# Another order of the eight experts in a two-block model kernel: where the three narrow experts stand

## The edit

Only the list of ranks by turn changes. Before, the rows by turn are 96, 64, 96, 96, 64, 96, 96, 64; after it they are 96, 96, 64, 96, 96, 64, 96, 64. `NARROW` follows from the list, and with it which turns run the narrow forms. The number of turns of each kind, the loads, their sizes and the ring stay as they are.

```diff
@@ -54,7 +54,7 @@
 FIRST = 96
 NAMES = FIRST + 2 * P
 WIDE = 64
-RANKED = [0, 5, 1, 2, 6, 3, 4, 7]
+RANKED = [0, 1, 5, 2, 3, 6, 4, 7]
 NARROW = [s < NE - 3 for s in RANKED]
```

## The computation

```python
def _moe(h, w_router, w_gate, w_up, w_down):
    xf = h.reshape(T, D)
    logits = jnp.einsum('td,de->te', xf, w_router, preferred_element_type=F32)
    top_logits, top_idx = lax.top_k(logits, TOP_K)          # TOP_K = 2
    gates = jax.nn.softmax(top_logits, axis=-1)
    flat_e = top_idx.reshape(-1)
    ...
    xs = xf[tok_sorted]
    group_sizes = jnp.bincount(flat_e, length=N_EXPERTS).astype(jnp.int32)   # N_EXPERTS = 8
    hid = jax.nn.silu(lax.ragged_dot(xs, w_gate, group_sizes)) * lax.ragged_dot(xs, w_up, group_sizes)
    ys = lax.ragged_dot(hid, w_down, group_sizes)           # EXPERT_FF = 3584
    ys = ys * gates.reshape(-1)[order][:, None].astype(ys.dtype)
    out = jnp.zeros_like(xf).at[tok_sorted].add(ys)
    return out.reshape(B, S, D)
```

## Baseline

| | |
|---|---|
| time, median of 3 runs | 1714.08 us (1712.45 to 1718.51) |
| the profiled execution: own time, span | 1715.64 us, 1713.8 us |
| TensorE busy | 1680.0 us (98%) |
| VectorE, ScalarE, GpSimd busy | 487.8, 303.5, 307.6 us |
| bytes moved, mean rate | 484.86 MB, 283 GB/s |

### Its profile

How to read it: one execution, slowest core, us unless ns; L and a number is a source line. 1 busy time by engine, 2 the same in 40 slices (tenths; PEclk the granted TensorE clock), 3 DMA queues, 4 the chain that set the end, 5 groups by cost and what they waited for, 6 DMA issues and landing times.

```text
span 1713.8 us, 25506 instructions
## 1 busy us (share of the span) xinstructions
PE 1680.0 (98%) x10998; PEld 820.3 (48%) x10998; DVE 487.8 (28%) x901; ACT 303.5 (18%) x599; POOL 307.6 (18%) x315
## 2 busy tenths in 40 slices
PE   8999999999999999999999999999999999999996
PEld 4585654456644454556644333444443334444332
DVE  3633544234632246446331000110111001111011
ACT  1212230225411100343201010110110102001011
POOL 0213330054477830434000000000000000000000
PEclk9999999999999999999999999999999999999999
DMA  9742227445225452544759999999999999999996
GB/s 329 272 150 100 99 78 226 142 148 195 101 98 197 145 199 92 199 147 148 283 221 392 421 423 423 417 425 420 381 418 419 426 420 422 422 406 397 421 420 275
DMA packets 114019, 484.86 MB, mean 283 GB/s; under 512 B 15828, under 2 KB 24421, under 8 KB 89966
## 3 DMA queue, kind: packets, MB, share of 16 engines
q1 hardware_dynamic: 106544, 466.53, 68.6%
q0 software_dynamic: 3056, 10.88, 1.7%
q10 hardware_dynamic: 4302, 5.75, 1.0%
HBM read 477.08 MB, written 8.15 MB: 283 GB/s over the span
## 4 chain that ended last, share of the span: by engine, by line
PE 89%; DMA 8%; DVE 1%; issue 1%; ACT 0%; SPq 0%; POOL 0%; ACTq 0%; DVEq 0%; POOLq 0%
PE bank L3497 23%; PE bank L1467 17%; PE bank L1455 16%; PE bank L3561 8%; PE bank L3513 7%; PE bank L3571 4%; DMA ring<-in_moe_w_up 3%; DMA ring<-in_moe_w_down 2%; PE bank L593 2%; PE bank L1478 2%; PE bank L3529 2%; DMA shift_rows<-ring 1%; DMA ring<-shift_rows 1%; PE bank L2093 1%; PE bank L673 1%; PE bank L3409 1%
## 5 line engine op out<-in xcount | busy, mean ns | idle before, releaser
L3497 PE MATMUL bank<-ring,work 128*64 128x512 f32 x1400 | 397.7, 601 | 6.5 <-DMA ring<-in_moe_w_up 6.5
L1455 PE MATMUL bank<-ring,work 128*128 128x512 f32 (+3 forms) x816 | 332.1, 564 | 2.8 <-ACT work L1692 2.1
L1455 PEld LDWEIGHTS bank<-ring,work 128*128 128x128 f32 x816 | 151.8, 193 | 162.7 <-issue 145.3
L1467 PE MATMUL bank<-ring,work 128*128 128x512 f32 (+1 forms) x522 | 223.0, 580 | 0.0
L3497 PEld LDWEIGHTS bank<-ring,work 128*64 128x64 f32 x1400 | 125.0, 138 | 204.6 <-issue 203.8
L3497 PE MATMUL bank<-work 128*64 128x512 f32 x392 | 172.7, 594 | 0.0
L3561 PE MATMUL bank<-ring,work 128*64 128x512 f32 x704 | 156.8, 595 | 4.4 <-DMA ring<-in_moe_w_down 4.4
L1467 PEld LDWEIGHTS bank<-ring,work 128*128 128x128 f32 x522 | 98.1, 190 | 112.9 <-issue 111.2
L3655 POOL DMA_DIRECT2D expert_rows<-work x7 | 3.6, 521 | 762.7 <-DVE work L3717 603.3
L3513 PE MATMUL bank<-ring,work 128*32 128x256 f32 x1736 | 125.4, 380 | 0.0
L1539 POOL TENSOR_TENSOR ring<-ring 128x512 f32<-128x512 f32 (+1 forms) x76 | 95.3, 1285 | 28.1 <-PE bank L1478 17.6
(11 more groups left out here) (476 smaller groups left out, 1638.0 us busy)
## 6 DMA issues: line engine op xcount, KB each, us to landing
ring<-in_moe_w_down SPq DMA_DIRECT2D x43, 2048.0 KB, 17.7
ring<-in_moe_w_gate SPq DMA_DIRECT2D x26, 2048.0 KB, 20.8
ring<-in_moe_w_up SPq DMA_DIRECT2D x24, 2048.0 KB, 17.5
ring<-in_w_in SPq DMA_DIRECT2D x20, 2048.0 KB, 8.7
ring<-in_moe_w_up SPq DMA_DIRECT2D x25, 1536.0 KB, 10.9
ring<-in_moe_w_gate SPq DMA_DIRECT2D x23, 1536.0 KB, 13.4
work<-in_moe_w_down SPq DMA_DIRECT2D x12, 2048.0 KB, 16.0
work<-in_moe_w_up SPq DMA_DIRECT2D x8, 2048.0 KB, 22.0
```

What stands on the lines that cost most here:

```text
L1455: mm = pe.matmul(banks(j)[:, 0:width], x[:, k0 + kt, tt * P:(tt + 1) * P], w[:, kt, c0:c0 + width], start=first and n == 0, stop=last and ...
L1467: mm = pe.matmul(core.banks(j)[:, 0:width], left[:, k, :], right[:, k, :], start=(first and k == 0), stop=(k == tiles - 1), skip_group_che ...
L3497: mm = pe.matmul(out[rows, :], xgT[:, q * tiles + k, 0:64], w[n][:, k, cols], start=(q == 0 and k == 0), stop=last)
```

## Measured

About level: a run takes 0.50% more time than it did.

The changed kernel took 1723.95 us (median of 6 runs, 1721.19 to 1725.34), the kernel before 1714.50 us beside it (6 runs, 1712.45 to 1718.51). The ratio is 1.0050, with a 95% interval of 1.0039 to 1.0061: 9.45 us slower. The profiled execution took 1724.39 us, with a span of 1722.6 us against 1713.8 us before.

What follows compares the result with a forecast made beforehand. TensorE limits 96-row turns and the weight stream 64-row turns; the last loads pace the end, so stream time lost to a full ring counts. +12.8 - 4.2 = +8.6 us gives 1722.5 us, range 1717.5 to 1726.5.

Steps and rivals of the forecast that it cites:

- What bounds the stage: In each expert's turn: TensorE limits 96 rows (117.2 us against 104.4 us of loading), the stream limits 64 (about 83 us).
- The rate: Weight stream when undisturbed: 422 GB/s, so one expert's 44.04 MB take 104.4 us.
- The term of the second turn: Second turn, now 96 rows, starts with a full ring: the stream must idle 117.2 - 104.4 = 12.8 us.
- The term of the seventh turn: Seventh turn now starts from a dry ring and loses nothing: 4.2 us come back.
- The turn that refills the ring: Turns three to six repeat the former two to five, with the same 4.7 us of stream time lost.
- The waits: Last turn: the net +8.6 us shows as longer TensorE waits on weights, with about 13 us of lead on entry.
- The way to a time that is not slower: Ring not full after turn one; if that absorbs all 12.8 us, about 1710 us; chance of faster 0.03, within 0.3% 0.14.

## Afterwards

### Why the prediction was right

The cause of the 9.45 us is that the weight stream is held up in the second turn. Both turns at the front now have 96 rows, so the second one begins with a full ring of nine slots, and the stream can bring in only what TensorE uses: 376 GB/s instead of 422 over 117.2 us, 12.8 us lost. The end of the kernel is paced by the last loads, so these 12.8 us move it, less 4.2 us that the seventh turn no longer loses and plus 0.9 us that the fifth loses beyond what the fourth lost before.

Step by step:

- What bounds the stage: a turn of 96 rows was said to be bound by TensorE (117.2 us of products over 104.4 us of transfers), one of 64 rows by the stream (82 to 83 us of products). This held. With the second turn cut from 96 to 64 rows, some 35 us of products disappeared and the kernel took 1710.86 us, only 13.1 us less than the changed kernel, or about 10 us by the two ratios to the kernel before. The Trainium skill, "Perfetto Trace Analysis", section "Identifying the Most-Contended Engine", says that the busy share of the products is a poor measure of how close TensorE is to its limit. That limit was not measured here. What the runs do show is that TensorE was busy 98% of the span before the change, and that taking products away still gave back only the time that the stream had lost.
- The rate: 422 GB/s was read from undisturbed turns before, and every undisturbed turn behind the change shows 421 or 422. The Trainium skill, "HBM Reference", section "Specifications (TRN2)", gives about 425 GB/s for a core that streams alone, and the trace agrees within 1%.
- The term of the second turn: 12.8 us were forecast from the two durations, on the ground that the first turn ends with a full ring, and 12.8 us measured. The loads were issued in pairs about 10 us apart there, each time when TensorE had given back two slots, and between the pairs the rate fell to 35 GB/s. The loss is a property of a full ring and not of the place: with turns two to five all of 96 rows, each ran at 376 to 378 GB/s and the kernel took 1756.43 us, 43.6 us more than the kernel before, where 42.3 had been worked out.
- The term of the seventh turn: 4.2 us were said to come back, since it starts from a dry ring, one in which no load is ready ahead of TensorE. It ran at 421 GB/s instead of 407; this held.
- The turn that refills the ring was said to lose 4.7 us as before. This was low: it lost 5.6 us (402 instead of 405 GB/s). The forecast of +8.6 us and 1722.5 us was accordingly a little under the measured +9.45 us and 1723.95 us. Single executions of one kernel lie several us apart (1712.45 to 1718.51 us), so the last microsecond can't be assigned with certainty.
- The waits were said to appear in the last turn. They did: 11.5 us on weights in it instead of 4.4 us.
- The way to a time that is not slower, a ring not yet full when the second turn begins, did not come about: the second turn ran at the rate of a full ring.

Two other explanations of the slowdown were tried and fell. It is not that only one turn of 96 rows stands in front of the last turn: with the front of the change alone (rows by turn 96, 96, 64, 96, 64, 96, 96, 64) the kernel was 0.72% slower (0.55 to 0.89%). It is not the 96-row turn beside the routing of the first turn: with the end of the change alone (96, 64, 96, 96, 96, 64, 96, 64) it was 0.71% slower (0.55 to 0.88%). Nor is it both at once, as the halves cost 12.9 and 12.8 us and the whole 9.45. Each half alone, like the whole, puts one turn of 96 rows where the ring is already full. And it is not contention between the 96-row products and the transfers: three such turns in a row ran at 421, 402 and 377 GB/s with the same products.

That the depth of the ring is what counts was shown directly. With one load less of lead the kernel before took 1730.93 us (1.0103, 1.0086 to 1.0120) and the changed one 1735.39 us, against 1712.85 us for the kernel before with nine loads. The gap between the orders halved from 9.45 to 4.5 us.

The sizes are less sure than the cause, and that the forecast came within 1 us of the 9.45 us is in part luck. By the same working the front and the end of the change alone were each expected to cost 8.6 us and cost 12.9 and 12.8 us (9.4 to 15.3 and 9.4 to 15.1 us by their intervals). Part of this is the yardstick: the kernel before, run again beside them, took 1712.83 us instead of 1714.50, and the traces, set against its profiled execution of 1715.64 us, give 10.7 and 9.5 us. In the front of the change alone the seventh turn lost 7.2 us instead of 4.2. One load less in the order before was expected to cost 13.6 us and cost 18.1 us; its seventh turn lost 117.4 x 38/422 = 10.6 us instead of the 8.7 worked out. In the changed order it was expected to give about 1733 us and gave 1735.39. With the front of the change alone, and with one load less in the order before, the turn of 64 rows ahead of the refilling waited longer than in the kernel before. How the loads in flight share the rate when a long wait ends, and so how full the ring is at that moment, was not traced: why more is lost there stays open.

### What to carry to other kernels

Where stages bound by the engine and stages bound by transfers alternate behind a ring of fixed depth, the order of the stages is a cost. Add up, stage by stage, what the ring wins and loses, and count the time in which it is full while the stream is what sets the end. Here each 96-row turn wins 12.8 us and two in a row from dry already overfill the ring by 4 to 7 us; a turn that starts full wastes all 12.8. The Trainium skill, "Perfetto Trace Analysis", section "Optimization Strategy", says that interleaving regimes with different limits may improve performance. The runs here agree: 1756.43 us with the five turns of 96 rows together, 1712.83 us beside it with the turns of 64 rows spread. Look for the loss in the rate by stage, not at the wait: the wait shows hundreds of microseconds later.

### What the hardware showed that was not expected

A wait on weights can cost TensorE more than its own length. In the run with the front of the change alone, TensorE sat idle for 6.72 us at the end of the fifth turn. Its windows around that wait:

```profile
1386.00:1390.00 4.00, 0.00 (x0) 0.00 (x0) 0.00 (x0) 0.00 (x0) 0.00 (x0) 0.50 1.01 423
1390.00:1394.00 4.00, 3.68 (x10) 1.38 (x12) 0.00 (x0) 0.00 (x0) 0.00 (x0) 0.50 1.02 429
1394.00:1398.00 4.00, 4.00 (x17) 1.29 (x15) 0.00 (x0) 0.00 (x0) 0.00 (x0) 0.75 1.02 426
1398.00:1402.00 4.00, 4.00 (x48) 1.68 (x48) 0.00 (x0) 0.00 (x0) 0.00 (x0) 1.00 1.01 420
```

The granted clock was 0.50, 1.2 GHz, in the idle stretch and in the 4 us behind it, and it was back at 1.00, 2.4 GHz, by 1398 us, some 8 us behind the end of the wait. The first 32 products behind the wait took 9.90 us instead of 7.02. Two waits of 1.23 and 1.26 us, which ended at 1375 and 1380 us, had left the clock at 1.00. The Trainium skill, "TensorE: Matmul & The Clock Gate", section "What's actually happening", knows the same two levels and calls the lower one the state of an idle array; this trace agrees. The clock fell to 0.50 in the kernel before too, whose first 32 products behind a wait of 3.18 us took 9.99 us. In the last turn of the changed kernel the products took 84.44 us of busy time at a mean clock of 0.97, against 81.21 us at 1.00 before. There the stream sets the pace, so part of this hides in the wait; how much of the 9.45 us it is was not separated. Over the whole kernel the products did not get longer: 1678.6 us against 1680.0.
